# Attention's triangle in two rounded passes, with the mixer's tiles and attention stages in another order

## The diff under test

The triangle and the ones become rounded tiles, and the softplus is split: ScalarE rounds it into one shared high buffer, VectorE subtracts into a low buffer of the item, and TensorE multiplies both. The sums of later keys are split likewise. Each item now has five stages at fixed distances, in quarters of a tile, from its start: z at 0, sp at 3, lo at 5, tri at 7, pv at 11. Two of the four gv tiles move behind the second q and k tiles. The product with the gate and the rounding of the gated values become two events. At the program's start the first weight tile is loaded and split in halves, and ScalarE copies every second x tile. In the values' stage of the first block the norm's spread comes after one triple of a tile, the turned values one tile earlier, and the roundings of the normed input stand elsewhere.

```diff
-TILE_KINDS = [("v", 4), ("q", 2), ("k", 2), ("gk", 2), ("gv", 4), ("q", 2), ("k", 2), ("gq", 2), ("gg", 4)]
+TILE_KINDS = [("v", 4), ("q", 2), ("k", 2), ("gk", 2), ("gv", 2), ("q", 2), ("k", 2), ("gv", 2), ("gq", 2), ("gg", 4)]
...
-    attend = {(8, 0): 0, (9, 0): 1, (10, 1): 2, (11, 2): 3, (13, 0): 4, (14, 2): 5, (17, 0): 6, (17, 3): 7, (18, 3): 8,
-              (19, 3): 9, (20, 3): 10, (21, 3): 11, (22, 3): 12, (23, 3): 13}
+    starts = [(8, 0), (9, 1), (10, 1), (11, 2), (12, 3), (14, 0), (15, 0), (16, 1), (17, 2), (18, 3), (19, 3), (21, 0)]
     others = {(9, 0): [("k_dec", 0)], (9, 3): [("turn_k", 0)], (10, 0): [("k_dec", 1)], (10, 3): [("turn_k", 1)],
-              (11, 1): [("turn_gv", 0)], (12, 1): [("turn_gv", 1)], (13, 1): [("turn_gv", 2)], (14, 1): [("turn_gv", 3)],
-              (15, 0): [("kv", 0)], (15, 2): [("kv", 1)], (16, 0): [("kv", 2)], (16, 2): [("kv", 3)],
-              (22, 1): [("silu", 0)], (23, 1): [("gated", 0), ("gated", 1)]}
+              (11, 1): [("turn_gv", 0)], (12, 1): [("turn_gv", 1)], (13, 0): [("kv", 0)], (13, 2): [("kv", 1)],
+              (17, 1): [("turn_gv", 2)], (18, 1): [("turn_gv", 3)], (18, 2): [("kv", 2)], (19, 0): [("kv", 3)],
+              (22, 2): [("silu", 0)], (23, 1): [("gmul", 0)]}
     for n in range(4):
         for part, kind in enumerate(("o", "ms", "unit", "turn_o")):
-            at = (23, 3) if (kind, n) == ("turn_o", 3) else (19 + n, part)
-            others[at] = [(kind, n)] + others.get(at, [])
+            at = 4 * (19 + n) + 1 + part
+            others.setdefault((at // 4, at % 4), []).insert(0, (kind, n))
+    attention = {}
+    for n, (t, part) in enumerate(starts):
+        for kind, later in (("z", 0), ("sp", 3), ("lo", 5), ("tri", 7), ("pv", 11)):
+            at = min(4 * t + part + later, 95)
+            attention.setdefault((at // 4, at % 4), []).append((kind, n))
...
     for t in range(8, 24):
         for part in range(PARTS):
             order.append(("part", (t, part * KT // PARTS, (part + 1) * KT // PARTS)))
             order += others.get((t, part), [])
-            if shaped:
-                order.append(("sp", shaped.pop()))
-            step = attend.get((t, part))
-            if step is not None:
-                if step < N_ITEMS:
-                    order.append(("z", step))
-                    shaped.append(step)
-                if step == 0:
-                    order.append(("decayed", 1))
-                if 1 <= step <= N_ITEMS:
-                    order.append(("tri", step - 1))
-                if step >= 2:
-                    order.append(("pv", step - 2))
-    order += [("silu", 1), ("gated", 2), ("gated", 3)]
+            order += sorted(attention.get((t, part), []), key=lambda event: ("lo", "sp", "z", "tri", "pv").index(event[0]))
+            if (t, part) == starts[0]:
+                order.append(("decayed", 1))
+    order += [("silu", 1), ("gmul", 1), ("gated", 0), ("gated", 1)]
...
+        E_lo = [scores_r[:, 2 * j * S:2 * (j + 1) * S] for j in range(3)]
+        E_hi = yb_r[:, 0:2 * S]
+        later_lo = [None, ssum_r[:, :], lo0[:, 6 * S:6 * S + 6 * P]]
+        later_hi = [None, spread_r[:, :], yb_r[:, 2 * S:2 * S + 6 * P]]
...
-            load_x(0)
-            unit(0, 0, w_in, 0, D)
-            for c in range(1, 4):
+            for half, landed in enumerate((first_landed, raw_landed[0])):
+                load_x(half)
+                ks = slice(half * HALF, (half + 1) * HALF)
+                sp.dma_start(raw[0][:, :].rearrange("p (k n) -> p k n", n=UNIT)[:, ks, :],
+                             rows(w_in)[:, ks, D:D + UNIT]).then_inc(landed, 16)
+            for c in range(2, 4):
                 load_x(c)
...
-            for kt in range(2):
-                stream(0, (0, 1), 1, made(MADE["x0"]), first=kt, last=kt + 1)
-                turn_x(2 + kt)
-            stream(0, (0, 1), 1, made(MADE["x0"]), first=2)
+            for k in range(2):
+                pe.wait_ge(first_lo, k + 1)
+                products(0, (k,), 1, made(MADE["x0"]), 0, 2)
+                if k == 0:
+                    turn_x(2)
+            products(0, (0, 1), 1, made(MADE["x0"]), 2, 3)
+            turn_x(3)
+            products(0, (0, 1), 1, made(MADE["x0"]), 3, HALF)
+            pe.wait_ge(w_lo_done, 2)
+            products(0, (0, 1), 1, made(MADE["x0"]), HALF, KT)
...
             for n in range(2, 8):
-                stream(n // 4, (n % 4,), 1)
                 if n == 2:
+                    stream(0, (n,), 1, first=0, last=1)
                     spread_rms("n1")
+                    stream(0, (n,), 1, first=1)
                     pe.wait_ge(table_kept, 2)
                 else:
-                    v_turn(n - 3)
-            v_turn(5)
+                    stream(n // 4, (n % 4,), 1)
+                v_turn(n - 2)
...
                 elif kind == "tri":
                     pair, which, blocks, width = item(n)
-                    sp, zb = E[n % 3], Z[n % 2]
-                    pe.wait_ge(sp_done, n + 1)
+                    halves, zb = (E_hi, E_lo[n % 3]), Z[n % 2]
+                    pe.wait_ge(sp_lo, n + 1)
                     for e in range(HEADS_AT_ONCE):
-                        pe.matmul(zb[:, e * S:e * S + width], neg_tri[:, :], sp[:, e * S:e * S + width],
-                                  start=False, stop=True, skip_group_check=True)
+                        for sp in halves:
+                            pe.matmul(zb[:, e * S:e * S + width], neg_tri[:, :], sp[:, e * S:e * S + width],
+                                      start=False, stop=True, skip_group_check=True)
                     if which > 0:
-                        pe.wait_ge(later_done, 4 * pair + 2 * which)
+                        pe.wait_ge(later_split, 2 * pair + which)
                     for e in range(HEADS_AT_ONCE):
                         if which == 0:
-                            old, cols = sp[:, e * S + 2 * P:e * S + 3 * P], P
+                            cols, old = P, [sp[:, e * S + 2 * P:e * S + 3 * P] for sp in halves]
                         else:
                             cols = (which + 1) * P
-                            old = later[which][:, e * cols:(e + 1) * cols]
-                        mm = pe.matmul(zb[:, e * S + P:e * S + P + cols], neg_one[:, :], old,
-                                       start=False, stop=True, skip_group_check=True)
+                            old = [sp[:, e * cols:(e + 1) * cols] for sp in (later_hi[which], later_lo[which])]
+                        for sp in old:
+                            mm = pe.matmul(zb[:, e * S + P:e * S + P + cols], neg_one[:, :], sp,
+                                           start=False, stop=True, skip_group_check=True)
                     mm.then_inc(tri_done, 1)
...
+            def first_weights(k, half, signal):
+                src = raw[0][:, half * HALF * UNIT:(half + 1) * HALF * UNIT].rearrange("p (k n) -> p k n", n=UNIT)
+                act.activation(w_hi[k][:, half * HALF * P:(half + 1) * HALF * P].rearrange("p (k n) -> p k n", n=P),
+                               src[:, :, k * P:(k + 1) * P], ACT.Copy).then_inc(signal, 1)
+
+            act.wait_ge(first_landed, 16)
+            first_weights(0, 0, first_hi)
             for d in range(2):
                 scale_x(d)
-            for k in range(2):
-                weights(0, k)
+            first_weights(1, 0, first_hi)
             for d in range(2, KT):
+                if d % 2 == 0:
+                    act.wait_ge(x_turned, d + 1)
+                    act.activation(tile(x, d), X_BANKS[d % 4][:, :], ACT.Copy).then_inc(act_kept, 1)
                 scale_x(d)
+                if d == 3:
+                    act.wait_ge(raw_landed[0], 16)
+                    for k in range(2):
+                        first_weights(k, 1, w_hi_done)
...
-            round_normed(0)
             for n in range(8):
                 q, k = n // 4, n % 4
+                if n >= 2:
+                    weights(q + 1, k)
                 act.wait_ge(bank_read[k], q + 1)
                 if n >= 2:
                     act.wait_ge(v_turned, n - 1)
                 act.activation(tb(n % 2), tA[n % 2][:, :], ACT.Gelu).then_inc(v_gelu, 1)
-                weights(q + 1, k)
+                if n < 2:
+                    weights(q + 1, k)
...
-                if n < KT - 1:
-                    round_normed(n + 1)
+                for m in ((), (0,), (1, 2), (3,), (4,), (5,), (6,), (7,))[n]:
+                    round_normed(m)
...
                 elif kind == "gated":
-                    act.wait_ge(value, VALUED["gla"] + n + 1)
-                    round_operand(0, 4 + n, scaled[n])
+                    for h in (2 * n, 2 * n + 1):
+                        act.wait_ge(value, VALUED["gla"] + h + 1)
+                        round_operand(0, 4 + h, scaled[h])
                 elif kind == "z":
                     e = heads(E[n % 3], 0, item(n)[3])
                     act.wait_ge(z_low, n + 1)
```

(174 more changed lines are left out.)

## What the kernel has to compute

```python
# first block
h = rmsnorm(x, norm_mix_g[l])
u, v, bg, cg, xs, ga, gb = jnp.split(jnp.einsum('bsd,dc->bsc', h, w_in[l]), split_at, axis=-1)
u = gelu(u)
v = rmsnorm(gelu(v), norm_v_g[l])
a = spatial_gating(u, v, w_s[l], b_s[l])
...
# second block: attention of 8 heads of 64
z = einsum('bhqd,bhkd->bhqk', qb, kb) * scale
log_one_minus = where(mask, log_sigmoid(-z), 0.0)
between = cumsum(shifted, axis=3, reverse=True)
weights = where(mask, exp(log_sigmoid(z) + between), 0.0)
o = einsum('bhqk,bhkd->bhqd', weights, vb)
...
o_gla = (rms-normed gla output * g_gla_out) * silu(gg)
mixed = concatenate([o_sb, o_gla]) @ w_out
```

## Where the time went without the edit

| of the span | value |
|---|---|
| TensorE busy | 1451.7 us (98%) |
| VectorE busy | 792.3 us (53%) |
| ScalarE busy | 553.2 us (37%) |
| chain of waits | PE 95%, DVE 2%, ACT 1%, issue 1% |
| 0 to 32 us | PE 24.41 of 32 busy, DVE 15.96, ACT 16.79 |
| 32 to 80 us | PE 44.41 of 48 busy, clock 0.96 |
| 900 to 980 us | PE 80.00 of 80 busy, DVE 45.88, ACT 30.57 |
| 1020 to 1054 us | PE 34.00 of 34 busy, DVE 18.49, ACT 20.01 |
| longest waits of PE, 0 to 80 us | 3.4 and 2.8 us for loads, 1.6 us for low halves of weights, 1.6 us for a low half of an operand |

### Its profile

How to read it: one execution, slowest core, us unless ns; L and a number is a source line. 1 busy time by engine, 2 the same in 40 slices (tenths; PEclk the granted TensorE clock), 3 DMA queues, 4 the chain that set the end, 5 groups by cost and what they waited for, 6 DMA issues and landing times.

```text
span 1481.4 us, 18214 instructions
## 1 busy us (share of the span) xinstructions
PE 1451.7 (98%) x6623; PEld 1178.9 (80%) x6623; DVE 792.3 (53%) x1032; ACT 553.2 (37%) x709; POOL 25.8 (2%) x48
## 2 busy tenths in 40 slices
PE   7999999999999999999999899999989999999997
PEld 6788888888888888888888777666778888888886
DVE  5756445566355445445545646455555554564564
ACT  4453213223224423314124434434535433552343
POOL 1000000000000000000000000000000000000000
PEclk9999999999999999999999899999999999999999
DMA  6242554334432243352422212111131332332221
GB/s 202 89 143 82 187 171 131 124 132 155 167 113 86 89 152 128 105 179 85 149 91 86 86 58 85 57 57 35 64 102 57 113 108 78 99 110 88 85 85 57
DMA packets 135341, 158.20 MB, mean 107 GB/s; under 512 B 2561, under 2 KB 129135, under 8 KB 135295
## 3 DMA queue, kind: packets, MB, share of 16 engines
q1 hardware_dynamic: 128544, 131.08, 27.2%
q0 software_dynamic: 6272, 26.31, 5.3%
q10 hardware_dynamic: 479, 0.17, 0.0%
HBM read 155.46 MB, written 2.10 MB: 106 GB/s over the span
## 4 chain that ended last, share of the span: by engine, by line
PE 95%; DVE 2%; ACT 1%; issue 1%; DMA 0%; ACTq 0%; DVEq 0%
PE bank L482 30%; PE bank L484 29%; PE bank L483 29%; PE aux L807 1%; PE aux L783 1%; PE aux L505 1%; PE bank L783 1%; ACT weights_hi L860 1%; DVE weights_lo L1233 0%; PE aux L597 0%; PE aux L686 0%; PE aux L775 0%; PE bank L775 0%; PE aux L518 0%; PE aux L793 0%
## 5 line engine op out<-in xcount | busy, mean ns | idle before, releaser
L482 PE MATMUL bank<-operand_hi,weights_hi 128*128 128x512 f32 x1936 | 764.5, 395 | 9.0 <-DVE operand_lo L1245 5.6
L483 PE MATMUL bank<-operand_lo,weights_hi 128*128 128x512 f32 x1936 | 756.6, 391 | 0.0
L484 PE MATMUL bank<-operand_hi,weights_lo 128*128 128x512 f32 x1936 | 756.3, 391 | 0.0
L482 PEld LDWEIGHTS bank<-operand_hi,weights_hi 128*128 128x128 f32 x1936 | 365.4, 189 | 93.6 <-issue 13.7
L484 PEld LDWEIGHTS bank<-operand_hi,weights_lo 128*128 128x128 f32 x1936 | 365.3, 189 | 76.9
L483 PEld LDWEIGHTS bank<-operand_lo,weights_hi 128*128 128x128 f32 x1936 | 365.7, 189 | 73.8
L1233 DVE TENSOR_TENSOR weights_lo<-raw,weights_hi 128x1024 fp32r<-128x1024 f32 (+1 forms) x244 | 296.1, 1214 | 147.5 <-ACT weights_hi L860 141.9
L860 ACT ACTIVATE weights_hi<-raw 128x1024 fp32r<-128x1024 f32 (+1 forms) x244 | 253.5, 1044 | 300.1 <-PE bank L484 300.1
L865 ACT ACTIVATE operand_hi<-value 128x512 f32 (+1 forms) x80 | 50.6, 633 | 116.4 <-DVE value L1457 34.0
L1718 DVE SCALAR_TENSOR_TENSOR conv_or_gate<-bank,vector_table,conv_or_gate 128x511 f32<-128x511 f32 x44 | 32.9, 747 | 80.6 <-ACT conv_or_gate L1176 78.7
L1243 DVE TENSOR_TENSOR operand_lo<-value,operand_hi 128x512 fp32r<-128x512 f32 (+1 forms) x80 | 55.0, 688 | 35.5 <-ACT operand_hi L865 35.5
(11 more groups left out here) (221 smaller groups left out, 696.7 us busy)
## 6 DMA issues: line engine op xcount, KB each, us to landing
raw<-in_w_in SPq DMA_DIRECT2D x40, 1024.0 KB, 5.4
raw<-in_w_ff SPq DMA_DIRECT2D x32, 1024.0 KB, 5.4
ada_or_attention<-in_w_ada POOLq DMA_DIRECT2D x16, 1536.0 KB, 7.5
raw<-in_w_up SPq DMA_DIRECT2D x22, 1024.0 KB, 5.1
raw<-in_w_out SPq DMA_DIRECT2D x8, 1024.0 KB, 4.9
raw<-in_w_down SPq DMA_DIRECT2D x8, 1024.0 KB, 5.0
raw<-in_w_proj_a SPq DMA_DIRECT2D x4, 1024.0 KB, 6.3
raw<-in_w_proj_b SPq DMA_DIRECT2D x4, 1024.0 KB, 6.3
```

The lines of the kernel that those rows point to most:

```text
L482: pe.matmul(dst[:, :], wh, ah, start=(kt == 0), stop=False)
L483: pe.matmul(dst[:, :], wh, al, start=False, stop=False)
L484: mm = pe.matmul(dst[:, :], wl, ah, start=False, stop=(kt == k_tiles - 1))
```

## Expected

The prediction took TensorE to bound the kernel where the change acts. It summed -13 us (triangle and ones), -4 (start) and +2 (triangle waits) to -15, giving 1466 us, range 1461 to 1473 us.

## On the chip

New time over old: 1.0037, so close to no change.

The changed kernel takes 1487.43 us, the median of six runs (1486.63 to 1488.45), beside 1483.07 us for the kernel before in its six runs. The ratio is 1.0037 with a 95% interval of 1.0026 to 1.0049: it is slower by 0.4%. The profiled execution took 1486.63 us, its span is 1485.0 us and the mean granted clock 0.988.

A forecast was written before the change was run, and what follows sets the result against it.

The forecast's parts named there:

- The triangle in two rounded passes: In the mixer, two rounded passes replace each triangle and ones product: 14 to 18.5 us left of 29.9, gain about 13.
- The low end put to the two passes: In the mixer, the least time left for triangle and ones after rounding: 14 us of 29.9.
- The start: First product begins near 9 us, not 11.67, and some of 3.6 us idle between 32 and 80 us goes; 4 us saved.
- The longer chain from scores to triangle: In the mixer, added rounding, subtraction and later sums against 2.7 us more distance; some triangles wait, 2 us lost.
- The tail of the gated values: After the mixer's last turn, before the next projection: about 5 us of cover, should hold.
- The strongest way to the slower side: In-order queues run behind, 12 triangles each wait 2 us, start gains nothing: 11 us more, 1492 us; slower given 0.03.
- busy only 55 to 60% of the time: ScalarE and VectorE load over the last 34 us of the second block's mixer, where TensorE never idles.

## Looking back

### Why the prediction was wrong

The prediction was 1466 us (1461 to 1473), about 15 us faster; the kernel took 1487.43 us, 4.4 us more than the kernel before.

The main cause: between 880 and 1060 us, in the changed mixer, TensorE waits 17.2 us where it never waited, mainly because two instructions stand in other engines' queues behind work that itself waits for TensorE or VectorE. VectorE's scaling of a state read of the gated linear attention stands behind a weight tile's low half; with the scaling put ahead, and nothing else changed, the kernel went from 1487.43 to 1478.78 us. ScalarE's exponential stands behind the rounding of the next item's softplus; with it put ahead too, the kernel took 1470.80 us. Together these 16.6 us are more than the 12.3 us by which the changed mixer is slower than the old one under the same start (1487.43 for 1475.17 us).

The steps of the prediction, one by one:

- The triangle in two rounded passes saves about 13 us of TensorE. Right: by the records the triangle and the ones went from 29.68 to 16.38 us. About 2 us of that came from the new places and not from the rounding: with the unrounded triangle at the new places the saving by rounding is 10 us by the records and 12 by the chain. (The low end put to the two passes, 14 us, is 14.7 when the ones' passes are counted by columns.)
- The start gives 4 us. Right in direction, and too small: the start and the values' stage alone bring the old kernel to 1475.17 us, 7.0 us less. The first product comes about 1 us earlier and not nearly 3, since the turns of x ahead of it wait for a load that ends at 8.80 us; but all 3.6 us of idle time between 32 and 80 us go, and with them a stretch at a lower clock (0.96 to 1.00).
- The longer chain from scores to triangle costs 2 us in waits. This is the step that failed. It compared the time of the added stages with the added distance between scores and triangle, and found them close. The triangles do wait little, 1.5 us. The prediction did not read what stands ahead of each instruction in its own engine's queue: the state reads' stages moved by one quarter of a tile, onto a tile's last quarter, and cost 8.4 us without touching the attention's chain; the exponential's place cost 4.8 us more. The waits are 17.2 us, not 2.
- Nothing was counted for the clock. After the gaps the granted clock falls to 0.86 in three stretches of 12 us (920, 1018 and 1048 us), which is 3 x 12 x 0.14 = 5 us of TensorE's work, by an estimate from these rows.
- The tail of the gated values, between the mixer's last turn and the next projection, was said to hold, and it does: TensorE idles only 0.3 us there.
- The strongest way to the slower side was put at 2 us of wait in each of 12 triangles, with nothing gained at the start. The side was right and the mechanism not: of the 17.2 us the four turns and two of the scores make 13.2, and the triangles 1.5; and the start gained.

That ScalarE and VectorE were busy only 55 to 60% of the time, on which the prediction leaned, said nothing about this. The Trainium skill, "PSUM — Partial Sum Buffer", section "Engine vs sequencer instructions", says that the queues of ScalarE and VectorE are strictly first in, first out. The trace agrees: the scaling, whose factors were there at 1016.83 us, starts at 1021.77 us, as the low half of the weights ends, although VectorE had idled 2.11 us ahead of that.

What stays open: with both instructions put ahead, the mixer gains only 1475.17 - 1470.80 = 4.4 us over the old one, with 6 us of waits left (2.5 us for a bank of state reads, 1.5 for the low half of the softplus, the rest smaller). The 2.5 us look like the same kind again: VectorE empties that bank at 1025.11 us, behind a weight tile's low half and two steps of a softplus that it began at 1022.26 us. Whether putting that ahead, or a wider spacing, would remove these waits was not tried. From that mixer's first product to the end of the norm behind it the idle time is 9.76 us, for 4.41 under the same start with the old mixer, and the large products take 185.73 us for 183.00.

### What to carry to other kernels

When stages of several chains are given new places in one fixed order, read for each stage, on each engine, what stands right ahead of it and what that waits for; distance along its own chain is not enough, and idle time on the engine is no cover. Here a stage that moved onto the last quarter of a tile landed behind the work that the end of the tile releases. And when TensorE is the bound, a gap costs more than its length, since the clock can fall behind it.

### What the runs showed of the hardware that was not expected

- A granted clock of 0.86 over 12 us followed gaps of no more than 2.8 us in one piece (2.84 us before the scores at 922.84 us). The length of a gap alone did not decide: in the kernel with the unrounded triangle waits of 1.2 and 2.1 us left the clock at 1.00 between 1000 and 1030 us, and the next one there, 2.1 us up to 1034.45 us, was followed by 0.91 over 1030 to 1048 us.
- The first full product behind products of another shape is dearer. Changed kernel, chain of waits:

```profile
935.53 0.85 PE aux L800 x4
936.38 0.43 PE bank L500
936.81 0.23 PE bank L501
```

After scores on 64 rows the first large product counts 0.43 us, not 0.23 as the next one, in a stretch at a clock of 1.00; so do those behind the products with the values on 64 columns. In the kernel before the triangle stood right behind the scores and paid it there: its four records count 1.49 us in a first or second item, and 1.29 with the same unrounded operands behind large products. Turns on all 128 rows and columns (0.44 us for four) leave the next product at 0.23. The Trainium skill, "TensorEngine Tiling (Array Packing)", section "Key Properties", says that a change of the tiling mode drains TensorE; these 0.2 us fit it, though no run here shows the drain itself.
